# Expert products of a mixture-of-experts layer: accumulating into two or three PSUM banks in turn

## The chip, the cores and the metric

The kernel runs on one core of one Trainium2 chip. The metric is the device time of one execution in microseconds (us). The kernel before took 3293.16 us, the median of three runs (3285.25, 3293.16, 3296.31). A trace of one further execution, taken by the hardware profiler, is what the profile and all rows below come from.

## The reference

One layer of an encoder on two request groups of 1024 and 2048 tokens with 1024 channels, all in fp32: RMSNorm, a token mixer (2-D Fourier transform for one half of the channels, banded attention for the other), a projection, and then the part that matters here, a mixture of 16 experts in which every expert chooses its tokens (128 of the first group, 256 of the second, 384 slots in all):

```python
aff = softmax(t @ w_router)
gates, idx = top_k(aff.T, cap)
xe = t[idx]
hid = silu(einsum('ecd,edf->ecf', xe, w_gate)) * einsum('ecd,edf->ecf', xe, w_up)
ye = einsum('ecf,efd->ecd', hid, w_down) * gates[..., None]
out = zeros.at[idx].add(ye)
```

w_gate, w_up and w_down are 16 matrices of 1024 x 1024 each. A final RMSNorm follows.

## The kernel before

The stages run one after the other: projection in, Fourier, attention, projection out, routing, experts, final norm. The change is in the expert stage alone (`experts`), which takes about half of the time.

**Precision.** Each fp32 operand is split into a high part (fp32r) and the rest, a low part. A product is three matmuls into the same PSUM bank: high x high, high x low, low x high (`three_pass`, lines 103 to 107). ScalarE makes the high parts and VectorE the low ones, by subtraction.

**Chunks.** The weights of an expert come in six chunks n of 1024 rows x 512 columns (2 MB): gate half 0, up half 0, gate half 1, up half 1, down half 0, down half 1. SP loads a chunk into one of three raw buffers when the low split of the chunk three before it is done (`load`). `split_hi` (L1149, ScalarE) and `split_lo` (L1154, VectorE) turn it into high and low parts, in four parts of two k rows each, into one of two buffers. So chunk n+1 can be split once chunk n-1 has been multiplied; chunk 1 of an expert waits for the end of the expert before (`d_mm`).

**Gate and up products (n = 0 to 3).** Eight PSUM banks exist. Chunk n fills banks 0 to 3 (gate) or 4 to 7 (up), one bank for each group j of 128 hidden columns: 8 k steps x 3 matmuls of 384 columns (the slots). When a bank is done, `f_mm` rises; ScalarE makes SiLU of the gate bank (L1478, `sg_done`), VectorE multiplies it with the up bank (L1556, `hid_done`), ScalarE makes the high part of that (L1468, `hidden_hi`), VectorE its low part (L1533, `hidden_lo`). `hid` has two buffers, so these steps go j by j. The one for the last j of an expert is `late`: it stands in the middle of `rows_hi` and `rows_lo`.

**Transposes.** After chunk 3, TensorE transposes the next expert's gathered rows (L1599), 24 transposes into the eight banks; bank k waits until SiLU or product has read it. ScalarE and VectorE make the high and low parts from there (`rows_hi` L1464, `rows_lo` L1509).

**Down product (n = 4, 5).** Token tiles st = 0 to 2 of 128 slots, a bank each (4 x half + st): 24 matmuls of 512 columns. `rows_read` makes tile st wait until rows_lo has read its bank. ScalarE scales the result into y (L1493) when `d_mm` rises; GpSimd adds y into x2 in memory (the scatter, L1440); y is one buffer, so half 1 waits for the scatter of half 0.

**Slot lists.** The list of the next expert's tokens is made meanwhile. VectorE makes a one-hot (L1516, six of them, the first two half as wide, one buffer), TensorE multiplies it with positions and gates into bank 7 (`slot_list`, L1580 and L1586: four or eight tiny matmuls). Before, list b follows group b of the chunks 0 and 1. `finish_list` (L1522 to L1529) reads bank 7 (`list_read`), which group j = 3 of chunk 1 then overwrites. GpSimd gathers the next rows from the list.

**Order.** Nothing plans at run time: each engine has its own list of instructions, written out in `expert` for that engine and run in order; a wait holds all that is behind it on its engine. A loop runs experts 0 to 14 (`more` is true), the last is written out once more without lists and transposes. TensorE's list is in lines 1612 to 1655, ScalarE's in 1472 to 1494, VectorE's in 1544 to 1571.

Of the kernel before, what the change touches and what calls it, by code (L numbers as in the profile page):

```python
# [31 lines left out]
P = 128  # L32
D = 1024
KT = D // P
# [14 lines left out]
SLOTS = sum(CAPS)  # L49
ST = SLOTS // P  # L50
# [1064 lines left out]
class ExpertWeights:  # L1115


    CPE, RAW, HL, PARTS, HC = 6, 3, 2, 4, 512
    KPP = KT // PARTS
# [223 lines left out]
def experts(nc, weights, ident_d, h2, x2, x2_left, left_in, pos_m, payload, onehot_row):  # L1343
# [4 lines left out]
    FT = HC // P  # L1348
    BATCH = 4
    NB = TT // BATCH  # L1350
    NB0 = SEQS[0] // P // BATCH
    SMAX = max(CAPS)
    ctx, sb, sem, ps = scope(nc, "p6")
    with ctx:
# [92 lines left out]
        @block.scalar  # L1447
        def _(act):
            def split_next(e, n, j, more):

                if not is_last_chunk(n, more):
                    if j == 0:
                        if n in (0, 5):
                            act.wait_ge(d_mm, e * (2 * ST) + (ST if n == 5 else 0))
                        else:
                            act.wait_ge(f_mm, e * (4 * FT) + n * FT)
                    weights.split_hi(act, e + (n + 1) // CPE, (n + 1) % CPE, j)

            def rows_hi(e, late):
                for k in range(KT):  # L1460
                    if k == KT // 2 and late:
                        hidden_hi(*late)
                    act.wait_ge(t_mm, e * KT + k + 1)
                    act.activation(xT_hi[:, k], ps[:, k, :SLOTS], ACT.Copy).then_inc(x_hi_done, 1)  # L1464

            def hidden_hi(e, half, j):
                act.wait_ge(hid_done, e * (2 * FT) + half * FT + j + 1)
                act.activation(hid_hi[:, half * FT + j], hid[:, j % 2], ACT.Copy).then_inc(hid_hi_done, 1)  # L1468

            rows_hi(0, None)  # L1470

            def expert(e, more):
                for half in range(2):
                    for j in range(FT):
                        split_next(e, 2 * half, j, more)
                        act.wait_ge(f_mm, e * (4 * FT) + 2 * half * FT + j + 1)
                        act.wait_ge(hid_done, e * (2 * FT) + (j + 1 if half else 0))
                        act.activation(sg[:, j], ps[:, j, :SLOTS], ACT.Silu).then_inc(sg_done, 1)  # L1478
                    for j in range(FT):
                        split_next(e, 2 * half + 1, j, more)  # L1480
                        if not late(half, j, more):
                            hidden_hi(e, half, j)
                if more:
                    rows_hi(e + 1, (e, 1, FT - 1))
                for half in range(2):
                    split_next(e, 4 + half, 0, more)
                    for st in range(ST):
                        split_next(e, 4 + half, st + 1, more)
                        if st == 0:
                            act.wait_ge(cur_done, e * 2 + 2)  # L1490
                            act.wait_ge(scattered, e * (32 * ST) + half * (16 * ST))
                        act.wait_ge(d_mm, e * (2 * ST) + half * ST + st + 1)
                        act.activation(y[:, st], ps[:, 4 * half + st], ACT.Copy,  # L1493
                                       scale=gate_cur[:, st]).then_inc(y_done[half], 1)

            over_experts(act, expert)

        @block.vector
        def _(dve):
            def split_next(e, n, j, more):  # L1500
                if not is_last_chunk(n, more):
                    weights.split_lo(dve, e + (n + 1) // CPE, (n + 1) % CPE, j)
# [40 lines left out]

            def expert(e, more):
                for half in range(2):
                    for j in range(FT):
                        if more and half == 0:
                            one_hots(e + 1, j)
                        split_next(e, 2 * half, j, more)
                    for j in range(FT):  # L1550
                        if more and half == 0 and FT + j < NB:
                            one_hots(e + 1, FT + j)
                        split_next(e, 2 * half + 1, j, more)
                        dve.wait_ge(f_mm, e * (4 * FT) + (2 * half + 1) * FT + j + 1)
                        dve.wait_ge(sg_done, e * (2 * FT) + half * FT + j + 1)
                        dve.tensor_tensor(hid[:, j % 2], ps[:, 4 + j, :SLOTS], sg[:, j], ALU.mult).then_inc(hid_done, 1)  # L1556
                        if not late(half, j, more):
                            hidden_lo(e, half, j)
                        if half == 0 and j == NB - FT - 1:
                            dve.wait_ge(list_done, e * 2 + 2)  # L1560
                            dve.wait_ge(scattered, e * (32 * ST))
                            dve.wait_ge(y_done[1], e * ST)
                            dve.tensor_copy(idx_cur[:, :], idx_next[:, :]).then_inc(cur_done, 1)
                            dve.tensor_copy(gate_cur[:, :], gate_next[:, :]).then_inc(cur_done, 1)
                            if more:
                                finish_list(e + 1)
                if more:
                    rows_lo(e + 1, (e, 1, FT - 1))
                for half in range(2):
                    for j in range(PARTS):  # L1570
                        split_next(e, 4 + half, j, more)
# [4 lines left out]
        def _(pe):  # L1576
# [32 lines left out]
            pe.wait_ge(ident_in, 16)  # L1609
            transpose_rows(0, True)  # L1610

            def expert(e, more):
                for n in range(4):
                    bank0 = 4 * (n % 2)
                    for j in range(FT):
                        if n == 0 and j == 0:
                            pe.wait_ge(y_done[0], e * ST)
                        elif n == 1 and j == 0:
                            pe.wait_ge(y_done[1], e * ST)
                        elif n == 1 and j == FT - 1 and more:  # L1620
                            pe.wait_ge(list_read, e + 2)
                        elif n == 2:
                            pe.wait_ge(sg_done, e * (2 * FT) + j + 1)
                        elif n == 3:
                            pe.wait_ge(hid_done, e * (2 * FT) + j + 1)
                        for k in range(KT):
                            if j == 0 and k % KPP == 0:
                                pe.wait_ge(w_lo_done, e * (CPE * PARTS) + n * PARTS + k // KPP + 1)
                            if n == 0 and j == 0:
                                pe.wait_ge(x_hi_done, e * KT + k + 1)  # L1630
                                pe.wait_ge(x_lo_done, e * KT + k + 1)
                            f = slice(j * P, (j + 1) * P)
                            last = three_pass(pe, ps[:, bank0 + j, :SLOTS], w_hi[:, n % HL, k, f], w_lo[:, n % HL, k, f],
                                              xT_hi[:, k], xT_lo[:, k], k == 0, k == KT - 1)
                        last.then_inc(f_mm, 1)
                        if more and n * FT + j < NB:
                            slot_list(e + 1, n * FT + j)
                if more:
                    transpose_rows(e + 1, False)
                for half in range(2):  # L1640
                    n = 4 + half
                    for st in range(ST):
                        if more:
                            rows_read(e + 1, 4 * half + st)
                        else:
                            pe.wait_ge(hid_done if half else sg_done, e * (2 * FT) + FT + st + 1)
                        for k in range(KT):
                            if st == 0 and k % KPP == 0:
                                pe.wait_ge(w_lo_done, e * (CPE * PARTS) + n * PARTS + k // KPP + 1)
                            if half == 0 and st == 0:  # L1650
                                pe.wait_ge(hid_lo_done, e * (2 * FT) + k + 1)
                            s = slice(st * P, (st + 1) * P)
                            last = three_pass(pe, ps[:, 4 * half + st], hid_hi[:, k, s], hid_lo[:, k, s],
                                              w_hi[:, n % HL, k], w_lo[:, n % HL, k], k == 0, k == KT - 1)
                        last.then_inc(d_mm, 1)

            over_experts(pe, expert)

# [162 lines left out]
```

## Time and profile before

| | |
|---|---|
| median of three runs | 3293.16 us |
| profiled execution | 3280.8 us, span 3278.9 us |
| mean granted TensorE clock | 0.947 of full speed |
| busy over the span | TensorE 2931.8 us (89%), VectorE 1455.7 (44%), ScalarE 1218.0 (37%), GpSimd 308.0 (9%) |
| expert stage | gate/up matmuls from 1540.6 to 3162.0 us, down from 1611.6 to 3194.5 |
| DMA | 427.11 MB, mean 130 GB/s |

A row of a timeline has the start in us from the start of the span, the duration in us, the engine, the line of the source, the operation, what it writes and reads, and its shape. Matmuls are pipelined: the duration of one reaches over the start of the next, so what a matmul costs in a stream is the distance between two starts. Busy time counts overlapping matmuls once. PE is TensorE, PEld its weight loads, DVE VectorE, ACT ScalarE, POOL GpSimd.

### The profile page before, as it was taken

How to read it: one execution, taken by the hardware profiler on the slowest of the kernel's cores; microseconds unless marked ns; L12 is line 12 of the kernel's file. 1: busy time of each engine (PE TensorE's matmuls, PEld its weight loads, DVE VectorE, ACT ScalarE, POOL GpSimd, SP SyncE). 2: the span in 40 equal slices, each digit the busy share in tenths (PEclk: the TensorE clock that was granted, in tenths of full speed). 3: DMA queues.
4: the chain of work that ended last, by engine and by line, in shares of the span. 5: the costliest groups of instructions: out<-in, count | busy, mean ns of one | idle time of the engine just before them, and what ended most of it. 6: DMA issues, size and time to landing. Idle time of an engine off the chain costs nothing. (4 is left out here: it accounts for less than half of the span.)

```text
span 3278.9 us, 44111 instructions
## 1 busy us (share of the span) xinstructions
PE 2931.8 (89%) x15447; PEld 2497.2 (76%) x15447; DVE 1455.7 (44%) x2897; ACT 1218.0 (37%) x2079; POOL 308.0 (9%) x256
## 2 busy tenths in 40 slices
PE   7999967687889799953999999999999999999990
PEld 5888866543344588843999999999999999999990
DVE  3122146365565233346454444444444444544334
ACT  3122134365666222211343443334433433434324
POOL 0000000011111000000111110111101111111100
PEclk9999988887999899976999999999999999999995
DMA  5121124233223344431445454454445544455428
GB/s 165 64 86 72 43 67 144 65 107 107 84 82 87 130 154 153 154 137 46 158 157 155 139 161 151 149 155 147 156 141 157 166 147 134 154 166 153 144 76 300
DMA packets 252843, 427.11 MB, mean 130 GB/s; under 512 B 12491, under 2 KB 97516, under 8 KB 252284
## 3 DMA queue, kind: packets, MB, share of 16 engines
q1 hardware_dynamic: 225980, 355.13, 31.4%
q0 software_dynamic: 26816, 71.38, 9.4%
q8 instruction: 27, 0.44, 0.1%
q14 instruction: 20, 0.16, 0.0%
HBM read 332.95 MB, written 93.52 MB: 130 GB/s over the span
## 5 line engine op out<-in xcount | busy, mean ns | idle before, releaser
L1154 DVE TENSOR_TENSOR we_lo<-we_raw,we_hi 128x1024 fp32r<-128x1024 f32 x384 | 467.3, 1224 | 603.6 <-ACT we_hi L1149 603.1
L105 PE MATMUL p_psum<-p_xT_hi,we_hi 128*128 128x384 f32 x2048 | 693.0, 338 | 0.0
L107 PE MATMUL p_psum<-p_xT_hi,we_lo 128*128 128x384 f32 x2048 | 685.3, 335 | 0.0
L106 PE MATMUL p_psum<-p_xT_lo,we_hi 128*128 128x384 f32 x2048 | 685.0, 334 | 0.0
L1149 ACT ACTIVATE we_hi<-we_raw 128x1024 fp32r<-128x1024 f32 x384 | 401.1, 1056 | 6.1 <-DMA we_raw<-w_gate 5.9
L106 PEld LDWEIGHTS p_psum<-p_xT_lo,we_hi 128*128 128x128 f32 x2048 | 384.7, 188 | 0.6
L105 PEld LDWEIGHTS p_psum<-p_xT_hi,we_hi 128*128 128x128 f32 x2048 | 384.4, 188 | 0.6
L107 PEld LDWEIGHTS p_psum<-p_xT_hi,we_lo 128*128 128x128 f32 x2048 | 384.4, 188 | 0.0
L105 PE MATMUL p_psum<-we_hi,p_hid_hi 128*128 128x512 f32 x768 | 300.2, 391 | 0.0
L107 PE MATMUL p_psum<-we_hi,p_hid_lo 128*128 128x512 f32 x768 | 299.0, 389 | 0.0
L106 PE MATMUL p_psum<-we_lo,p_hid_hi 128*128 128x512 f32 x768 | 298.8, 389 | 0.0
L1468 ACT ACTIVATE p_hid_hi<-p_hid 128x384 fp32r<-128x384 f32 x128 | 67.7, 529 | 340.7 <-DVE p_hid L1556 340.7
L1493 ACT ACTIVATE p_y<-p_psum,p_gate_cur 128x512 f32<-128x512 f32 x96 | 66.0, 688 | 331.6 <-PE p_psum L107 201.4
L1478 ACT ACTIVATE p_sg<-p_psum 128x384 f32<-128x384 f32 x128 | 63.0, 492 | 287.7 <-PE p_psum L107 287.5
L1440 POOL DMA_INDIRECT x_left<-p_y,p_idx_cur x48 | 83.2, 1733 | 917.0 <-issue 839.3
L105 PE MATMUL p_psum<-p_h_hi,p_w_hi 128*128 128x512 f32 x432 | 168.9, 391 | 0.0
L105 PE MATMUL p_psum<-wo_hi,p_m_hi 128*128 128x512 f32 x384 | 155.0, 404 | 14.9 <-DVE p_m_lo L1046 14.9
L106 PE MATMUL p_psum<-p_h_lo,p_w_hi 128*128 128x512 f32 x432 | 168.1, 389 | 0.0
L107 PE MATMUL p_psum<-p_h_hi,p_w_lo 128*128 128x512 f32 x432 | 168.1, 389 | 0.0
L107 PEld LDWEIGHTS p_psum<-we_hi,p_hid_lo 128*128 128x128 f32 x768 | 144.2, 188 | 30.2
L106 PEld LDWEIGHTS p_psum<-we_lo,p_hid_hi 128*128 128x128 f32 x768 | 144.2, 188 | 29.5
L105 PEld LDWEIGHTS p_psum<-we_hi,p_hid_hi 128*128 128x128 f32 x768 | 144.2, 188 | 29.3
(211 smaller groups left out, 4482.3 us busy)
## 6 DMA issues: line engine op xcount, KB each, us to landing
we_raw<-w_gate SPq DMA_DIRECT2D x32, 2048.0 KB, 7.7
we_raw<-w_up SPq DMA_DIRECT2D x32, 2048.0 KB, 8.0
we_raw<-w_down SPq DMA_DIRECT2D x32, 2048.0 KB, 7.9
zT<-p_z SPq DMA_DIRECT2D x54, 256.0 KB, 2.0
p_x<-x POOLq DMA_DIRECT2D x6, 2048.0 KB, 8.2
p_q_raw<-zT SPq DMA_DIRECT2D x96, 128.0 KB
p_m_raw<-mixT SPq DMA_DIRECT2D x24, 512.0 KB, 4.4
p_x<-x SPq DMA_DIRECT2D x24, 512.0 KB, 5.0
```

The lines of the kernel that those rows point to most:

```text
L105: pe.matmul(out, lhi, rhi, start=first, stop=False)
L106: pe.matmul(out, lhi, rlo, start=False, stop=False)
L107: return pe.matmul(out, llo, rhi, start=False, stop=last)
L1149: act.activation(self.hi[:, n % self.HL, ks], self.raw[:, n % self.RAW, ks], ACT.Copy).then_inc(self.hi_done, 1)
L1154: dve.tensor_tensor(self.lo[:, n % self.HL, ks], self.raw[:, n % self.RAW, ks], self.hi[:, n % self.HL, ks].bitcast(F32), ALU.subtract).th ...
L1440: pool.indirect_dma_start(out=x2[half], out_offset=bass.IndirectOffsetOnAxis(ap=idx_cur[:, st:st + 1], axis=0), in_=y[:, st, :], in_offset ...
L1468: act.activation(hid_hi[:, half * FT + j], hid[:, j % 2], ACT.Copy).then_inc(hid_hi_done, 1)
L1478: act.activation(sg[:, j], ps[:, j, :SLOTS], ACT.Silu).then_inc(sg_done, 1)
L1493: act.activation(y[:, st], ps[:, 4 * half + st], ACT.Copy, scale=gate_cur[:, st]).then_inc(y_done[half], 1)
```

## The change

Three things change in the expert stage.

- Gate and up products: two column groups go together. In each k step the three passes of group `pair` and of group `pair + 1` alternate, so each matmul writes another bank than the one before. The waits of both groups stand ahead of the pair (`enter`), and both finish at its end. Lists 0 and 2 follow the pairs of chunk 0; lists 1, 3, 4 and 5 are put between k steps (`list_at`).
- Down product: k is the outer loop. Each pass goes over the three token tiles. The three `rows_read` waits stand ahead of the half, and the three tiles finish together.
- ScalarE and VectorE follow: all four splits of a chunk first, then the four SiLUs or products; ScalarE's four splits ahead of the three y of a half.

```diff
@@ -1471,21 +1471,23 @@
 
             def expert(e, more):
                 for half in range(2):
+                    for j in range(PARTS):
+                        split_next(e, 2 * half, j, more)
                     for j in range(FT):
-                        split_next(e, 2 * half, j, more)
                         act.wait_ge(f_mm, e * (4 * FT) + 2 * half * FT + j + 1)
                         act.wait_ge(hid_done, e * (2 * FT) + (j + 1 if half else 0))
                         act.activation(sg[:, j], ps[:, j, :SLOTS], ACT.Silu).then_inc(sg_done, 1)
+                    for j in range(PARTS):
+                        split_next(e, 2 * half + 1, j, more)
                     for j in range(FT):
-                        split_next(e, 2 * half + 1, j, more)
                         if not late(half, j, more):
                             hidden_hi(e, half, j)
                 if more:
                     rows_hi(e + 1, (e, 1, FT - 1))
                 for half in range(2):
-                    split_next(e, 4 + half, 0, more)
+                    for j in range(PARTS):
+                        split_next(e, 4 + half, j, more)
                     for st in range(ST):
-                        split_next(e, 4 + half, st + 1, more)
                         if st == 0:
                             act.wait_ge(cur_done, e * 2 + 2)
                             act.wait_ge(scattered, e * (32 * ST) + half * (16 * ST))
@@ -1543,27 +1545,29 @@
 
             def expert(e, more):
                 for half in range(2):
+                    for j in range(PARTS):
+                        split_next(e, 2 * half, j, more)
+                    if more and half == 0:
+                        for b in range(FT):
+                            one_hots(e + 1, b)
+                    for j in range(PARTS):
+                        split_next(e, 2 * half + 1, j, more)
+                        if more and half == 0 and j < NB - FT:
+                            one_hots(e + 1, FT + j)
+                    if half == 0:
+                        dve.wait_ge(list_done, e * 2 + 2)
+                        dve.wait_ge(scattered, e * (32 * ST))
+                        dve.wait_ge(y_done[1], e * ST)
+                        dve.tensor_copy(idx_cur[:, :], idx_next[:, :]).then_inc(cur_done, 1)
+                        dve.tensor_copy(gate_cur[:, :], gate_next[:, :]).then_inc(cur_done, 1)
+                        if more:
+                            finish_list(e + 1)
                     for j in range(FT):
-                        if more and half == 0:
-                            one_hots(e + 1, j)
-                        split_next(e, 2 * half, j, more)
-                    for j in range(FT):
-                        if more and half == 0 and FT + j < NB:
-                            one_hots(e + 1, FT + j)
-                        split_next(e, 2 * half + 1, j, more)
                         dve.wait_ge(f_mm, e * (4 * FT) + (2 * half + 1) * FT + j + 1)
                         dve.wait_ge(sg_done, e * (2 * FT) + half * FT + j + 1)
                         dve.tensor_tensor(hid[:, j % 2], ps[:, 4 + j, :SLOTS], sg[:, j], ALU.mult).then_inc(hid_done, 1)
                         if not late(half, j, more):
                             hidden_lo(e, half, j)
-                        if half == 0 and j == NB - FT - 1:
-                            dve.wait_ge(list_done, e * 2 + 2)
-                            dve.wait_ge(scattered, e * (32 * ST))
-                            dve.wait_ge(y_done[1], e * ST)
-                            dve.tensor_copy(idx_cur[:, :], idx_next[:, :]).then_inc(cur_done, 1)
-                            dve.tensor_copy(gate_cur[:, :], gate_next[:, :]).then_inc(cur_done, 1)
-                            if more:
-                                finish_list(e + 1)
                 if more:
                     rows_lo(e + 1, (e, 1, FT - 1))
                 for half in range(2):
@@ -1609,32 +1613,48 @@
             pe.wait_ge(ident_in, 16)
             transpose_rows(0, True)
 
+            list_at = {(0, 2, 3): 1, (1, 0, 1): 3, (1, 0, 4): 4, (1, 0, 6): 5}
+
+            def enter(e, n, j, more):
+
+                if n == 0 and j == 0:
+                    pe.wait_ge(y_done[0], e * ST)
+                elif n == 1 and j == 0:
+                    pe.wait_ge(y_done[1], e * ST)
+                elif n == 1 and j == FT - 1 and more:
+                    pe.wait_ge(list_read, e + 2)
+                elif n == 2:
+                    pe.wait_ge(sg_done, e * (2 * FT) + j + 1)
+                elif n == 3:
+                    pe.wait_ge(hid_done, e * (2 * FT) + j + 1)
+
             def expert(e, more):
                 for n in range(4):
                     bank0 = 4 * (n % 2)
-                    for j in range(FT):
-                        if n == 0 and j == 0:
-                            pe.wait_ge(y_done[0], e * ST)
-                        elif n == 1 and j == 0:
-                            pe.wait_ge(y_done[1], e * ST)
-                        elif n == 1 and j == FT - 1 and more:
-                            pe.wait_ge(list_read, e + 2)
-                        elif n == 2:
-                            pe.wait_ge(sg_done, e * (2 * FT) + j + 1)
-                        elif n == 3:
-                            pe.wait_ge(hid_done, e * (2 * FT) + j + 1)
+                    for pair in range(0, FT, 2):
+                        for j in (pair, pair + 1):
+                            enter(e, n, j, more)
                         for k in range(KT):
-                            if j == 0 and k % KPP == 0:
+                            if pair == 0 and k % KPP == 0:
                                 pe.wait_ge(w_lo_done, e * (CPE * PARTS) + n * PARTS + k // KPP + 1)
-                            if n == 0 and j == 0:
+                            if n == 0 and pair == 0:
                                 pe.wait_ge(x_hi_done, e * KT + k + 1)
-                                pe.wait_ge(x_lo_done, e * KT + k + 1)
-                            f = slice(j * P, (j + 1) * P)
-                            last = three_pass(pe, ps[:, bank0 + j, :SLOTS], w_hi[:, n % HL, k, f], w_lo[:, n % HL, k, f],
-                                              xT_hi[:, k], xT_lo[:, k], k == 0, k == KT - 1)
+                                pe.wait_ge(x_lo_done, e * KT + max(k + 1, 2))
+                            first, second = (slice(j * P, (j + 1) * P) for j in (pair, pair + 1))
+                            one, two = (ps[:, bank0 + j, :SLOTS] for j in (pair, pair + 1))
+                            hi, lo, start, stop = w_hi[:, n % HL, k], w_lo[:, n % HL, k], k == 0, k == KT - 1
+                            pe.matmul(one, hi[:, first], xT_hi[:, k], start=start, stop=False)
+                            pe.matmul(two, hi[:, second], xT_hi[:, k], start=start, stop=False)
+                            pe.matmul(one, hi[:, first], xT_lo[:, k], start=False, stop=False)
+                            pe.matmul(two, hi[:, second], xT_lo[:, k], start=False, stop=False)
+                            done = pe.matmul(one, lo[:, first], xT_hi[:, k], start=False, stop=stop)
+                            last = pe.matmul(two, lo[:, second], xT_hi[:, k], start=False, stop=stop)
+                            if more and (n, pair, k) in list_at:
+                                slot_list(e + 1, list_at[n, pair, k])
+                        done.then_inc(f_mm, 1)
                         last.then_inc(f_mm, 1)
-                        if more and n * FT + j < NB:
-                            slot_list(e + 1, n * FT + j)
+                        if more and n == 0:
+                            slot_list(e + 1, pair)
                 if more:
                     transpose_rows(e + 1, False)
                 for half in range(2):
@@ -1644,15 +1664,20 @@
                             rows_read(e + 1, 4 * half + st)
                         else:
                             pe.wait_ge(hid_done if half else sg_done, e * (2 * FT) + FT + st + 1)
-                        for k in range(KT):
-                            if st == 0 and k % KPP == 0:
-                                pe.wait_ge(w_lo_done, e * (CPE * PARTS) + n * PARTS + k // KPP + 1)
-                            if half == 0 and st == 0:
-                                pe.wait_ge(hid_lo_done, e * (2 * FT) + k + 1)
-                            s = slice(st * P, (st + 1) * P)
-                            last = three_pass(pe, ps[:, 4 * half + st], hid_hi[:, k, s], hid_lo[:, k, s],
-                                              w_hi[:, n % HL, k], w_lo[:, n % HL, k], k == 0, k == KT - 1)
-                        last.then_inc(d_mm, 1)
+                    for k in range(KT):
+                        if k % KPP == 0:
+                            pe.wait_ge(w_lo_done, e * (CPE * PARTS) + n * PARTS + k // KPP + 1)
+                        if half == 0:
+                            pe.wait_ge(hid_lo_done, e * (2 * FT) + k + 1)
+                        hi, lo, start, stop = w_hi[:, n % HL, k], w_lo[:, n % HL, k], k == 0, k == KT - 1
+                        for st in range(ST):
+                            pe.matmul(ps[:, 4 * half + st], hid_hi[:, k, st * P:(st + 1) * P], hi, start=start, stop=False)
+                        for st in range(ST):
+                            pe.matmul(ps[:, 4 * half + st], hid_hi[:, k, st * P:(st + 1) * P], lo, start=False, stop=False)
+                        for st in range(ST):
+                            last = pe.matmul(ps[:, 4 * half + st], hid_lo[:, k, st * P:(st + 1) * P], hi, start=False, stop=stop)
+                            if stop:
+                                last.then_inc(d_mm, 1)
 
             over_experts(pe, expert)
 
```

## Rows read from the trace of the kernel before

**Rows 1.** Page, slices: busy tenths of TensorE in 40 equal slices.

```profile
PE   7999967687889799953999999999999999999990
```

**Rows 2.** One expert's stretch: length, then each engine's busy us (count), clock, DMA share, GB/s.

```profile
2162.80:2266.50 103.70, 103.70 (x594) 97.10 (x593) 48.24 (x61) 40.66 (x56) 14.03 (x9) 1.00 0.49 152
```

**Rows 3.** Waits, 1609.1 to 3164.5 us: who, for whom; total us, times, longest.

```profile
PEld p_psum L1586 <- issue: 11.0, 70, 0.2
```

**Rows 4.** Timeline of TensorE: around a slot list, a group change, the transposes.

```profile
2166.82 0.34 PE L107 MATMUL p_psum<-p_xT_hi,we_lo 128*128 128x384 f32 x1
...
2167.04 0.24 PE L1586 MATMUL p_psum<-payload,p_onehot 128*128 x4
...
2167.40 0.34 PE L106 MATMUL p_psum<-p_xT_lo,we_hi 128*128 128x384 f32 x1
...
2226.90 0.33 PE L107 MATMUL p_psum<-p_xT_hi,we_lo 128*128 128x384 f32 x1
2227.07 0.33 PE L105 MATMUL p_psum<-p_xT_hi,we_hi 128*128 128x384 f32 x1
...
2231.23 2.78 PE L1599 MATMUL p_psum<-p_ident,p_xe 128*128 128x128 f32 x24
2233.77 0.47 PE L105 MATMUL p_psum<-we_hi,p_hid_hi 128*128 128x512 f32 x1
```

**Rows 5.** Timeline of TensorE: end of the first token tile of a down product.

```profile
2239.09 0.39 PE L107 MATMUL p_psum<-we_hi,p_hid_lo 128*128 128x512 f32 x1
2239.32 0.39 PE L105 MATMUL p_psum<-we_hi,p_hid_hi 128*128 128x512 f32 x1
```

**Rows 6.** Timeline of TensorE in the Fourier stage: first and last of ten matmuls.

```profile
599.80 0.39 PE L105 MATMUL p_psum<-p_tab_hi,p_w_hi 128*128 128x512 f32 x1
...
601.84 0.39 PE L105 MATMUL p_psum<-p_tab_hi,p_w_hi 128*128 128x512 f32 x1
```

**Rows 7.** Timeline around an expert's start: TensorE's last down matmul, then ScalarE.

```profile
2162.58 0.39 PE L107 MATMUL p_psum<-we_hi,p_hid_lo 128*128 128x512 f32 x1
...
2157.79 0.69 ACT L1493 ACTIVATE p_y<-p_psum,p_gate_cur 128x512 f32<-128x512 f32 x1 [8.52 <-DMA x_left<-p_y,p_idx_cur]
...
2159.32 0.68 ACT L1493 ACTIVATE p_y<-p_psum,p_gate_cur 128x512 f32<-128x512 f32 x1
2159.89 1.06 ACT L1149 ACTIVATE we_hi<-we_raw 128x1024 fp32r<-128x1024 f32 x1
2163.01 0.69 ACT L1493 ACTIVATE p_y<-p_psum,p_gate_cur 128x512 f32<-128x512 f32 x1 [2.05 <-PE p_psum L107]
...
2165.01 1.06 ACT L1149 ACTIVATE we_hi<-we_raw 128x1024 fp32r<-128x1024 f32 x1
```

**Rows 8.** Timeline of VectorE: low splits, the second one-hot, the read of bank 7.

```profile
2132.76 2.35 DVE L1154 TENSOR_TENSOR we_lo<-we_raw,we_hi 128x1024 fp32r<-128x1024 f32 x2
...
2166.10 1.22 DVE L1154 TENSOR_TENSOR we_lo<-we_raw,we_hi 128x1024 fp32r<-128x1024 f32 x1 [3.29 <-ACT we_hi L1149]
2167.43 0.69 DVE L1516 TENSOR_TENSOR p_onehot<-onehot_row,pos_m 128x512 bf16<-128x512 bf16 x1
...
2191.36 0.17 DVE L1522 COPY p_found<-p_psum 128x15 f32<-128x15 f32 x1
```

**Rows 9.** Timeline of VectorE: hidden products, their low parts, the low parts of rows.

```profile
2227.36 0.56 DVE L1556 TENSOR_TENSOR p_hid<-p_psum,p_sg 128x384 f32<-128x384 f32 x1 [0.83 <-PE p_psum L107]
2228.51 0.56 DVE L1533 TENSOR_TENSOR p_hid_lo<-p_hid,p_hid_hi 128x384 fp32r<-128x384 f32 x1 [0.59 <-ACT p_hid_hi L1468]
...
2231.52 0.56 DVE L1556 TENSOR_TENSOR p_hid<-p_psum,p_sg 128x384 f32<-128x384 f32 x1 [0.83 <-PE p_psum L107]
...
2234.15 0.55 DVE L1533 TENSOR_TENSOR p_hid_lo<-p_hid,p_hid_hi 128x384 fp32r<-128x384 f32 x1
2234.62 1.95 DVE L1509 TENSOR_TENSOR p_xT_lo<-p_psum,p_xT_hi 128x384 fp32r<-128x384 f32 x4
```

**Rows 10.** One stretch of attention, columns as in rows 2.

```profile
946.40:949.80 3.40, 2.16 (x12) 1.36 (x11) 1.38 (x6) 2.53 (x6) 0.33 (x1) 1.00 0.14 46
```

## The prediction

> **What bounds the kernel now.** I read the page's slices first: from slice 20 of 40 on TensorE stands at 9 in every slice but the last [rows 1]. Next the busy times of one whole expert, 2162.8 to 2266.5 us: TensorE is busy all of its 103.7 us at granted clock 1.00, VectorE 48 and ScalarE 41 [rows 2]. Then the waits of the expert stage: nearly all belong to GpSimd, VectorE and ScalarE; what TensorE's side shows is 70 short waits before the small list products, 11 us in 1555, put down to issue [rows 3]. So the stage is one unbroken stream of matmuls, and anything that delays TensorE is paid in full, at each expert. The stream is 384 matmuls of 384 columns, 144 of 512, 24 transposes and six slot lists. I count starts, not durations, since durations overlap: 0.173 us from start to start at 384 columns, 0.227 at 512 [rows 4, 5]. 384 x 0.1733 + 144 x 0.2267 + 2.54 (transposes, 2231.23 to 2233.77) = 101.7 us. A list of four matmuls adds 0.23 us (2166.82 to 2167.40 is 0.58, where two starts alone would be 0.35), one of eight somewhat more, say 0.3; two and four of them are 1.7 us. That makes 103.4 of 103.7 us. Removing waits can thus win at most 0.3 us per expert, 5 us in 16.
>
> **Part 1, the new order of matmuls.** Number, columns and weight loads stay. At full clock, 2.4 GHz, 384 columns are 160.0 ns and 512 are 213.3, so each matmul spends 13.3 ns over its columns. If writing the same bank twice in a row were the reason, that is the prize: 528 x 16 = 8448 matmuls x 13.3 ns = 112 us. The kernel before already changes bank at the end of every column group and token tile, so the trace answers. At 2227.07 the last column group of the last gate/up chunk begins, after 24 matmuls into another bank (the stream ends at 2231.23, and 24 starts are 4.16 us): it starts 0.17 us after its predecessor, as all others do [rows 4]. In the down product the token tile changes at 2239.09/2239.32 (L107 to L105): the first tile's 24 starts of 0.227 us from 2233.77 end there, with 0.1 us for its waits. The step is 0.23 like the others [rows 5]. The Fourier stage changes bank every sixth matmul, and nine steps in a row, 599.80 to 601.84, take 2.04 us, 0.227 each [rows 6]. So changing bank is worth nothing here: 0, with bounds 0 and 112 us of gain, the value taken being the one three places show.
>
> The Trainium skill ("TensorE: Matmul & The Clock Gate", Back-to-back issue gap) gives a floor of 2.5 ns over the columns for full-clock matmuls. If the new order reached that floor, the gain would be an estimated 8448 x 10.8 ns = 91 us. The trace's stream stays at 13.3 ns across bank changes too, so it gives no reason to expect it.
>
> **Part 2, the expert's start.** Let X be the start of the first gate/up matmul (2162.81, one step after 2162.58). Before, only the last tile's y remains at X+0.2: 2163.01, 0.43 us after the start of its last matmul (2162.58). At 2165.01, 2.00 later and with a table load between, follows the first high split [rows 7]. After, the three tiles end 0.23 us apart, at the very end: y at X-0.25, +0.32, +0.89 (0.57 from 2159.32 to the next). The first high split is 2.00 after the last y: X+2.89. VectorE's first low split comes 1.09 after that (2165.01 to 2166.10), X+3.98, and the four follow at 1.13 (two in 2.35 us, 1.22 each) [rows 8]. Before, the first one-hot was made ahead of these splits; now it stands behind all four: X+8.5, done X+9.2 with its 0.69 us. TensorE ends its first pair at X+48 x 0.1733 = X+8.3 and needs that one-hot for list 0. Everything behind it on TensorE's queue waits: **+0.9 us**. Bounds: 0.5 (splits of ScalarE hide part) and 1.3 (a further table load).
>
> **Part 3, the list before bank 7.** With list 0 at 9.2, pair 2 and list 1 end at X+18.0, and chunk 1 of the products begins at 18.3. ScalarE's splits of the next chunk start at some 19.2 (two SiLUs first), VectorE's first low split 1.09 later. One-hot 4 follows at 21.4, and list 4 is issued at 23.8 (five k steps of 1.04 us plus list 3). A one-hot starts 0.39 us after a list of four (2167.04, 2167.43), 0.5 after one of eight, and a wide one takes VectorE about as long as a split: 24.3 to 25.5 [rows 4, 8]. Then VectorE first makes two more low splits (to 27.8), copies index and gate and reads bank 7 (0.17 us, at 2191.36), done about 28.15. TensorE is at the group that writes bank 7 at 18.3 + 8.3 + three lists of 0.3 = 27.5: **+0.6 us**. Bounds 0.2 and 1.0. Before, TensorE reached that group at X + 7 groups x 4.16 + five lists, some 2193, over one us behind the read.
>
> **Part 4, transposes and the start of the down product.** Let E be the end of the gate/up stream (2231.23). Before, VectorE has one product left there (2231.52, 0.46 after the last matmul's start), and TensorE starts the down product at E+2.54, since it needs only the first rows_lo [rows 9]. After, columns 2 and 3 end together. The product for j=2 is at E+0.11, the low part at E+1.26 (1.15 after its product, with ScalarE's high part between: 2227.36 to 2228.51), the product j=3 at E+1.73. Transposes are hardly held: the last needs it at E+2.3 instead of 2.2. But rows_lo now begins at E+2.2 (0.47 as 2234.15 to 2234.62) at a pitch of 0.46 (four in 1.95 us), and the waits for banks 0, 1 **and** 2 all stand ahead of the first down matmul; the third is done at E+3.7. TensorE starts at E+3.75: **+1.2 us**; bounds 0.8 and 1.6.
>
> The Trainium skill ("Perfetto Trace Analysis", Matmuls) says that independent groups should rotate through banks so that emptying one overlaps the next group's products. That speaks against this change: groups now end in twos and threes. The rows above price what it means here.
>
> **At nothing.** The high splits of the next expert's chunk 0 stand ahead of the y that waits for the scatter (one was made behind it, at 2159.89); that frees ScalarE, but TensorE did not wait there. y of half 0 and its scatter end 0.7 us later; that scatter releases the next y at 2157.79, so at 2158.5 then, and the new first y wants it only at X-0.25, 4 us later. Were that cover gone, each us would move the start of the splits, which part 2 makes critical. SP's loads follow the low splits, which stay 10 us or more ahead of their use. The hidden parts are read later than before (k outermost).
>
> **Sum.** 0.9 + 0.6 + 1.2 = 2.7 us for each of the 15 experts with a successor, 40.5 us. The first has no y ahead, so 0.5 less; the last ends its y 0.7 later. 41 us, bounds 1.5 x 15 = 22 and 3.9 x 15 = 58. Against the profiled execution (3280.8 us, span 3278.9) this is 3322; the median of the runs lies 12.4 higher at 3293.2, so the time should be about 3334.
>
> **Rivals.** *A, the forecast*: three new waits, no gain from banks; 3334, own range 3315 to 3351; chance 0.70. *B, they cancel*: each matmul behind a changed bank saves some 5 ns (41 us / 8448 = 4.9 ns), which starts printed to 10 ns would barely show at a single change; 3293, within 0.3%; for it, only that single changes are not alternation; 0.12. *C, the bank turnaround is real*: it shows only when every neighbour changes, saving up to 13.3 ns; it decides from 4.9 ns on; in full -112 + 41 = -71, 3222; against it the Fourier stage; 0.10. *D, the clock*: the idle 1.2 us beside the transposes lets the granted clock fall to 1.2 GHz behind it. [...] Against it: in attention the clock reads 1.00 where TensorE is busy only 2.16 of 3.40 us [rows 10]; 0.08. The Trainium skill ("TensorE: Matmul & The Clock Gate", A second HAM failure mode: psum-queue depth-cycling) tells of a kernel whose clock swung because it idled briefly between groups as it cycled banks; by the rows above it would be D.
>
> **How the numbers follow.** 0.3%, 10 us, is what a measurement can tell from no change. Slower: A and D, 0.78; same: B, 0.12; faster: C, 0.10. The range leaves out C, half of B and the far end of D: 3297 to 3360.
>
> **What would show it.** Right: an expert's period of 106.4 instead of 103.7 us, idle time before list 0 put down to VectorE's one-hot, before the third group of chunk 1, and between the transposes and the down product; starts still 0.173 and 0.227 apart. Wrong: starts at 0.160 to 0.168 inside a pair (C or B), a granted clock below 1 in the expert stage (D), or a period that stays 103.7.

## The result and the profile after

The changed kernel took 3337.11 us (median of four runs, 3330.86 to 3343.13) against 3292.44 before (also the median of four): a ratio of 1.0138, 95% interval 1.0111 to 1.0165, so 44.7 us slower (37 to 54). The forecast was 3334 and slower.

In the page's slices TensorE looks as full as before; the loss is too small for tenths. The line answers to [rows 1]:

```profile
PE   7999968697988799935999999999999999999990
```

A stretch as long as one expert shows it (columns as in [rows 2]): 107.0 us instead of 103.7, the same clock, and for the first time TensorE is idle, 2.2 us.

```profile
2192.90:2299.90 107.00, 104.79 (x595) 97.37 (x594) 46.58 (x60) 39.77 (x57) 14.51 (x9) 1.00 0.48 147
```

The waits of the expert stage, 1620 to 3200 us, name three engines' work that holds TensorE (who <- for whom: total us, times, longest). Before, this view had no line that begins with PE, only issue before the lists [rows 3]:

```profile
PE p_psum L1674 <- DVE p_xT_lo L1511: 15.4, 15, 1.0
PE p_psum L1590 <- DVE p_onehot L1518: 11.9, 14, 1.0
...
PE p_psum L1646 <- DVE p_found L1524: 4.9, 14, 0.4
```

Three timelines of one expert each show one of them. First the expert's start, ScalarE, then VectorE, then TensorE. Splits and table load stand behind all three y; the one-hot behind four splits; the list behind the one-hot, with its four small products drawn out to 0.55 us [rows 7, 8 and 4]:

```profile
2297.62 1.85 ACT L1495 ACTIVATE p_y<-p_psum,p_gate_cur 128x512 f32<-128x512 f32 x3 [10.69 <-PE p_psum L1678]
2299.49 1.28 ACT L1149 ACT_TABLE_LOAD   x1
2300.78 3.90 ACT L1149 ACTIVATE we_hi<-we_raw 128x1024 fp32r<-128x1024 f32 x4
...
2301.88 4.63 DVE L1154 TENSOR_TENSOR we_lo<-we_raw,we_hi 128x1024 fp32r<-128x1024 f32 x4 [13.12 <-ACT we_hi L1149]
2306.42 0.68 DVE L1518 TENSOR_TENSOR p_onehot<-onehot_row,pos_m 128x512 bf16<-128x512 bf16 x1
...
2306.22 0.18 PE L1584 MATMUL p_psum<-p_zeros,onehot_row 128*128 128x15 bf16 x1
2307.25 0.55 PE L1590 MATMUL p_psum<-payload,p_onehot 128*128 x4 [0.84 <-DVE p_onehot L1518]
```

Then bank 7, VectorE and TensorE: two splits run ahead of the read, and 0.67 us lie between two starts where 0.17 would do:

```profile
2323.85 2.35 DVE L1154 TENSOR_TENSOR we_lo<-we_raw,we_hi 128x1024 fp32r<-128x1024 f32 x2
...
2326.26 0.16 DVE L1524 COPY p_found<-p_psum 128x15 f32<-128x15 f32 x1
...
2325.81 0.34 PE L1651 MATMUL p_psum<-p_xT_hi,we_lo 128*128 128x384 f32 x1
2326.48 0.44 PE L1646 MATMUL p_psum<-p_xT_hi,we_hi 128*128 128x384 f32 x1 [0.33 <-DVE p_found L1524]
```

And the transposes, TensorE and VectorE. The down product starts 3.91 us after them, not 2.54; two hidden products stand ahead of rows_lo where one did [rows 4 and 9]:

```profile
2261.24 2.89 PE L1603 MATMUL p_psum<-p_ident,p_xe 128*128 128x128 f32 x24
2265.15 0.70 PE L1674 MATMUL p_psum<-we_hi,p_hid_hi 128*128 128x512 f32 x2 [1.03 <-DVE p_xT_lo L1511]
...
2261.35 0.56 DVE L1568 TENSOR_TENSOR p_hid<-p_psum,p_sg 128x384 f32<-128x384 f32 x1 [4.99 <-PE p_psum L1650]
2262.49 0.56 DVE L1535 TENSOR_TENSOR p_hid_lo<-p_hid,p_hid_hi 128x384 fp32r<-128x384 f32 x1 [0.59 <-ACT p_hid_hi L1468]
2262.97 0.55 DVE L1568 TENSOR_TENSOR p_hid<-p_psum,p_sg 128x384 f32<-128x384 f32 x1
2263.44 1.94 DVE L1511 TENSOR_TENSOR p_xT_lo<-p_psum,p_xT_hi 128x384 fp32r<-128x384 f32 x4
```

Going through the starts of one expert and summing what each exceeds its usual step by, the two kernels differ by 1.28 us at list 0, 0.61 at bank 7 and 1.38 at the transposes and the down product: 3.27, the whole difference of the periods. Inside a pair and across the three tiles the starts remain 0.173 and 0.227 us apart.

The profiled execution lasted 3339.7 us, 59 more than that of before. Some 49 of these lie in the expert stage (1654.3 us before, 1702.9 now, from the start of the first gate matmul to that of the last down matmul) and 9 ahead of it: the stage starts at 1549.8 instead of 1540.6. The code there is the same, and in the profiles below it starts anywhere from 1539.4 to 1556.2, so those 9 say nothing.

### The profile page after: what moved, and what is told of

Same layout as the page of the kernel before. It is cut to its first block and busy times, and to the rows that moved or that the text cites. A ratio compares the mean times of both kernels' runs of the same rounds, so it can differ in the third digit from the quotient of the medians.

```text
span 3337.8 us, 44160 instructions
## 1 busy us (share of the span) xinstructions
PE 2962.6 (89%) x15447; PEld 2506.3 (75%) x15447; DVE 1430.1 (43%) x2897; ACT 1203.9 (36%) x2079; POOL 316.0 (9%) x256
## 5 line engine op out<-in xcount | busy, mean ns | idle before, releaser
L1154 DVE TENSOR_TENSOR we_lo<-we_raw,we_hi 128x1024 fp32r<-128x1024 f32 x384 | 446.8, 1218 | 556.8 <-ACT we_hi L1149 554.7
L1149 ACT ACTIVATE we_hi<-we_raw 128x1024 fp32r<-128x1024 f32 x384 | 375.4, 1064 | 6.0 <-DMA we_raw<-w_gate 5.8
L1674 PE MATMUL p_psum<-we_hi,p_hid_hi 128*128 128x512 f32 x768 | 217.0, 391 | 15.4 <-DVE p_xT_lo L1511 15.4
L1678 PE MATMUL p_psum<-we_hi,p_hid_lo 128*128 128x512 f32 x768 | 215.8, 389 | 0.0
L1676 PE MATMUL p_psum<-we_lo,p_hid_hi 128*128 128x512 f32 x768 | 215.8, 389 | 0.0
L1495 ACT ACTIVATE p_y<-p_psum,p_gate_cur 128x512 f32<-128x512 f32 x96 | 59.1, 687 | 359.1 <-PE p_psum L1678 337.2
```

What stands on the lines that cost most here:

```text
L1149: act.activation(self.hi[:, n % self.HL, ks], self.raw[:, n % self.RAW, ks], ACT.Copy).then_inc(self.hi_done, 1)
L1154: dve.tensor_tensor(self.lo[:, n % self.HL, ks], self.raw[:, n % self.RAW, ks], self.hi[:, n % self.HL, ks].bitcast(F32), ALU.subtract).th ...
L1674: pe.matmul(ps[:, 4 * half + st], hid_hi[:, k, st * P:(st + 1) * P], hi, start=start, stop=False)
L1676: pe.matmul(ps[:, 4 * half + st], hid_hi[:, k, st * P:(st + 1) * P], lo, start=False, stop=False)
L1678: last = pe.matmul(ps[:, 4 * half + st], hid_lo[:, k, st * P:(st + 1) * P], hi, start=False, stop=stop)
```

## The experiments

"Period" is the distance between the transposes of successive experts, the median of 13 in each profile (the two ahead of them are left out: the first is shorter, and the second is the first whole expert). In the kernel before the 13 lie within 0.1 us of each other, in the changed one within 0.25; that is finer than the times. Ratios are to the kernel before, with 95% intervals; those of one group shared its runs.

| kernel | period, us | ratio |
|---|---|---|
| before | 103.68 | 1 |
| changed | 106.97 | 1.0138 (1.0111 to 1.0165) |
| e1, same bank | 107.09 | 1.0146 (1.0130 to 1.0162) |
| e2, down order alone | 103.93 | 1.0011 (1.0001 to 1.0022) |
| e3, pairs alone | 105.32 | 1.0082 (1.0064 to 1.0100) |
| e4, three waits away | 103.90 | 1.0015 (1.0002 to 1.0027) |
| e5, one-hot first | 105.71 | 1.0084 (1.0057 to 1.0112) |
| e6, list read early | 106.37 | 1.0122 (1.0093 to 1.0152) |
| e7, last chunk by groups | 105.83 | 1.0108 (1.0082 to 1.0134) |
| e8, all waits away | 103.68 | 1.0000 (0.9988 to 1.0012) |

**e1: the order kept, the bank not changed.**

```diff
-one, two = (ps[:, bank0 + j, :SLOTS] for j in (pair, pair + 1))
+one = two = ps[:, bank0 + pair + (k >= KT // 2), :SLOTS]
...
-pe.matmul(ps[:, 4 * half + st], ...)
+pe.matmul(ps[:, 4 * half + k // 3], ...)
```

> The changed kernel with its order, waits and semaphores kept, but neighbouring matmuls write one bank again: both groups of a pair write the first group's bank for k 0 to 3 and the second's for k 4 to 7; the three token tiles of a down half write one bank for k 0 to 2, the next for 3 to 5, the third for 6 and 7 (this mixes the sums, so part of the computation is changed). Theory W (banks worth nothing, three waits cost 3.27 us per expert): starts stay 0.173 and 0.227 us apart, period of an expert 106.9 to 107.0 us as in the changed kernel, time 3337 +- 8, about 1.4% over before. Theory M (alternation saves something, the waits cost more than they look): longer than the changed kernel; with 5 ns per matmul 2.6 us per expert, period 109.6, time about 3379.

The sums are mixed here, but the order, the waits and the sizes are those of the changed kernel. The ratio is too, and undisturbed experts take the same 106.9 to 107.0 us. TensorE's stream in a pair now writes one bank and steps by 0.173 all the same: without the longest and shortest twentieth of the steps, the mean step from 1700 to 3100 us is 173.5 ns at 384 columns and 226.7 at 512, in this kernel, the changed one, e8 and the one before alike. Six of the 13 periods were longer, 107.4 to 109.3. In them ScalarE's y began late, because the scatter of half 0 landed late (the waits name the scatter six times here, twice in the changed kernel; why it is late is told below, at nothing), and the one-hot and list 0 went late with it. Two of the six (109.3 and 109.1) also hold a fall of the clock (below), which no theory had asked of this kernel.

**e2: the down product's order alone.** The kernel before with the new loops of the down product and ScalarE's four splits ahead of the three y.

> The kernel before with only the down product's new order (k outermost, three token tiles in turn, ScalarE's four splits ahead of the three y); gate and up products, lists and VectorE's order as before. Theory W: no list wait (the first one-hot is ahead of the splits), at E only one hidden product is left, so the third rows_lo ends at about E+2.54 and the down product starts at E+2.6 to 2.7: +0.1 us. Period 103.7 to 103.9, time 3293 +- 6, same as before. Theory M: 144 alternating starts save up to 13.3 ns each, 1.9 us per expert (5 ns: 0.7 us): period 101.8 to 103.0, time 3262 to 3282, starts below 0.227.

Period +0.25, of which the start of the down product is 0.235: its first matmul starts 0.264 us behind the last transpose, before 0.028. That is more than the 0.1 us expected. 144 matmuls per expert change bank at every step and save nothing.

**e3: the pairs alone.** The changed kernel with the down product and ScalarE's y of before.

> The changed kernel with only the gate/up part: the down product and ScalarE's y and splits as before. Theory W: y ends 0.7 us earlier than in the changed kernel, so the wait before list 0 falls from 1.3 to 0.6 us; the wait before bank 7 stays 0.6; the down product needs only the first rows_lo, 0.93 us earlier than the third: 1.4 falls to 0.45. Together 1.65 us per expert: period 105.3, time 3317 (+0.75%). Theory M: 384 alternating starts save up to 13.3 ns each (5 ns: 1.9 us per expert): period 103.4 or less, time 3289 or less.

105.32 as theory W had it. The starts show 0.58 at list 0, 0.61 at bank 7, 0.45 at transposes and down product.

**e4: the three waits taken away by order.** e5, e6 and e7 together:

> The changed kernel with the three waits taken away by order: VectorE makes the first one-hot ahead of the four splits, reads bank 7 ahead of the last two splits of chunk 2, and the last gate/up chunk (n = 3) goes group by group again; chunks 0 to 2 in pairs and the down product k outermost stay. Theory W: what is left is at most 0.1 to 0.2 us at the start of the down product: period 103.8 to 103.9, time 3295 +- 6, same as before. Theory M: 432 of 528 matmuls per expert alternate; at 5 ns 2.2 us per expert: period 101.6, time 3260, faster than before.

The period is 103.90, the ratio 1.0015, with 432 of 528 matmuls alternating. No line that begins with PE is left in its waits; the 0.235 us of e2 are still there (2.776 us from the first transpose to the first down matmul, before 2.538).

**e5 to e7: one edit each to the changed kernel.**

```diff
+one_hots(e + 1, 0)            # e5: ahead of the four split_next of half 0
...
+finish_list(e + 1)            # e6: ahead of the last two split_next of chunk 2
...
+if n == 3: one group j after the other, as before   # e7
```

> The changed kernel with one edit: VectorE makes the first one-hot of an expert ahead of the four low splits. Theory W, each wait has its own cause: the wait before list 0 (1.28 us with its slow first products) goes, those before bank 7 (0.61) and at the down product (1.38) stay: period 105.7, time 3318 against the 3337 of the changed kernel, 0.8% over before. Rival P, the waits are one lag of VectorE that is only passed on: the next wait grows by what this one loses, period 106.9, 1.4% over before.

> The changed kernel with one edit: VectorE copies the index and reads bank 7 ahead of the last two splits of chunk 2 instead of behind them. Theory W: the wait before the group that writes bank 7 goes (0.61 us): period 106.35, 1.2% over before. Rival P: period 106.9.

> The changed kernel with one edit: the last gate/up chunk (n = 3) goes group by group, not in pairs. Theory W: of the 1.38 us around transposes and down product 0.23 are left, as in the kernel with the down order alone: period 105.8, 0.9% over before. With the two edits before, the three gains add up to 3.04 us, what the kernel with all of them gained. Rival P: period 106.9, or a gain that overlaps the others, so that the three add up to more or less than 3.04.

The periods fall by 1.26, 0.60 and 1.14: 3.00 in sum, against 3.07 in e4. So the waits are separate and add up; none is passed on whole (rival P). In e6, for instance, the other two stand as they did (the same view of the waits):

```profile
PE p_psum L1592 <- DVE p_onehot L1518: 12.7, 14, 1.3
```

**e8: the last 0.2 us.** e4 with each tile's wait for its bank directly ahead of its first matmul.

> The kernel with the three waits taken away, and the wait of each token tile for its bank moved to stand directly ahead of that tile's first matmul. Theory W: the last 0.23 us at the down product go too: period 103.7, the same time as before within 0.1%; the new matmul order without waits is worth exactly nothing. Rival: alternation saves what the waits hid: faster than before.

A stretch as long as one expert (columns as in [rows 2]) has TensorE busy for all of its 103.70 us at full clock, as before:

```profile
2133.20:2236.90 103.70, 103.70 (x595) 97.06 (x593) 46.72 (x60) 39.86 (x56) 14.88 (x9) 1.00 0.50 152
```

Ratio 1.0000, interval 0.9988 to 1.0012: the new order of matmuls, freed from all its waits, is worth nothing (432 of the 528 matmuls of an expert alternate; chunk 3 goes by groups). It is no version that beats the one before.

**e9 and e10: what the 13 ns are.** Both read the upper halves of the fp32 operands of the down product as bf16, every second element.

```diff
+as_bf = lambda t, c: t.bitcast(BF16).rearrange('p (c two) -> p c two', two=2)[:, c, 1]
```

> The kernel before with its order, but the down product reads the upper halves of its fp32 operands as bf16 (stationary and moving; the product is coarser, so part of the computation is changed). It asks what the 13.3 ns over the columns are. If they belong to loading fp32 weights beside the stream, the starts of the 512-column matmuls fall from 0.227 to about 0.213 to 0.220 us, still with one bank 24 times in a row. If they belong to accumulating into the bank written last, they stay 0.227.

> The same with the new down order, so every neighbour writes another bank. If banks are worth nothing in bf16 either, the starts are those of the kernel with one bank. If the bank was hidden behind the fp32 weight load, they are shorter here than there.

Weight loads fell from 188 to 96 ns, the starts only from 227 to 225 ns with one bank (e9) and 226 with three (e10), medians over the expert stage. Neither half of the first expectation held: not the weight load, not the bank. e9's rows:

```profile
2144.93 0.39 PE L105 MATMUL p_psum<-we_hi,p_hid_hi 128*128 128x512 bf16 x1
...
2146.95 0.39 PE L105 MATMUL p_psum<-we_hi,p_hid_hi 128*128 128x512 bf16 x1
```

Nine steps in 2.02 us. e10 also kept ScalarE's order of before, one split of the next chunk between the y. That cost some 2 us per expert (period 105.89, against 103.93 in e2, which moved the splits, and 103.39 in e9): the y of half 1 waited for the scatter in all 15 experts and began 0.5 to 1.2 us after the first gate matmul, the splits between them went late, and the first chunk waited for its low parts.

```profile
PE p_psum L105 <- DVE we_lo L1154: 26.4, 30, 1.9
```

**e11 and e12: contiguous operands.** The down product's matmuls multiply columns of a constant bf16 table, side by side, so the down product itself is left out.

```diff
-... hid_hi[:, k, s], hid_lo[:, k, s], w_hi[:, n % HL, k], w_lo[:, n % HL, k] ...
+... flat[:, s], flat[:, k * P:(k + 1) * P], wide, wide ...   # wide = flat[:, 1024:1536]
```

> The kernel before with its order, but the down product's matmuls multiply 128 contiguous bf16 columns of a constant table by 512 others (the down product is left out by that). Both operands are then contiguous bf16. Rival R, the 13 ns come from how the operands are read: starts fall to 0.214 to 0.217 us. Rival S, they come with each change of weights: starts stay about 0.225.

> The same operands in the new down order (k outermost, three banks in turn, ScalarE's splits ahead of the y). Theory W: the starts of the kernel with one bank, whatever they are. Theory K, the bank costs something that the slower operands hid: shorter starts than there.

Now the steps are 216 ns (medians, at least 215), again with one bank (e11) and with three (e12, here in groups of three, 1.94 us for nine):

```profile
2232.58 0.38 PE L105 MATMUL p_psum<-payload 128*128 128x512 bf16 x1
...
2233.22 0.38 PE L105 MATMUL p_psum<-payload 128*128 128x512 bf16 x1
```

```profile
2228.11 0.81 PE L1657 MATMUL p_psum<-payload 128*128 128x512 bf16 x3
...
2230.05 0.81 PE L1657 MATMUL p_psum<-payload 128*128 128x512 bf16 x3
```

Rival R held: of the 13.3 ns some 11 went with operands of 2 bytes side by side. The single executions took 3263.5 and 3261.0 us beside 3284.9 of the kernel before, one execution of each. What in the reading costs it stays open: e11 differs from e9 in the step of the moving operand, in that of the weights, and in that it reads the same 512 columns every time.

## Why the prediction was right

**No gain from banks.** It rested on three places of the trace where the bank changes without a shorter step. e1 (same order, one bank) and e8 (432 of 528 matmuls alternate, no wait) settle it from both sides, and e11 and e12 repeat it where the 13 ns are nearly gone. Rivals B and C are out: B needed 4.9 ns per matmul, and e8's interval of +-0.12%, 4 us over 6912 alternating matmuls, allows 0.6 ns. The mean steps given at e1 agree to 0.1 ns.

**The expert's start.** With X the first gate/up matmul (2297.87 in the trace), the prediction had the first high split at X+2.89, the low splits from X+3.98, the one-hot at X+8.5 to 9.2. Measured: 2.91, 4.01, 8.55 to 9.23. The term was mis-sized in what follows: 0.9 said, 1.28 measured. The list starts 0.15 after the one-hot's end, and its four products then start 0.125 us apart, not 0.025, which is another 0.3.

**Bank 7.** Forecast: read done at X+28.15, TensorE due at 27.5, 0.6 late. Measured: read done at 28.55, TensorE due at 28.1 (0.17 after 2325.81), 0.50 late, and the step after it is 0.28 instead of 0.17: 0.61 together. The size came out right by luck in part: both ends were forecast about half a microsecond early, and the longer step behind the wait was not in the sum.

**The down product.** Forecast E+3.75, measured E+3.91 (E = 2261.24): 1.38 for 1.2. Each VectorE start (E+0.11, 1.26, 1.73, 2.20) was met to 0.01, and so was the end of the third rows_lo (E+3.68). What was mis-sized is the step behind it: TensorE started 0.24 us after that end, not 0.05. The fourth product holds the transposes into bank 7 by 0.11; that is hidden in the wait that follows.

**At nothing.** That ScalarE's high splits had to move was treated as a bonus; e10 shows that it was needed, some 2 us per expert without it. The scatter's slack was given as 4 us, taken from a kernel in which it lands 9.4 to 10.0 us after its start in every expert. In the changed kernel it takes 12.7 to 13.9 in each of the 15 experts with a successor, so nearly all of the slack is gone, and in two of them it released the y itself. SP's loads were put at nothing too, and they are the likely reason. ScalarE's four splits now stand ahead of the y, the low splits follow, and SP loads the next up chunk, 2 MB, already while the scatter is under way. The two rows are that load, before and after; the scatters began at 2148.18 and 2283.95, 14.3 and 5.0 us ahead of it:

```profile
2162.45 0.38 SPq L1138 DMA_DIRECT2D we_raw<-w_up  x1
...
2288.98 0.37 SPq L1138 DMA_DIRECT2D we_raw<-w_up  x1
```

The third of the three scatter DMAs, issued 4.3 us after the first, then takes 8.4 to 9.6 us to land, before 5.1 to 5.7. All 14 profiles fit: 9.2 to 10.0 us in the four kernels with the down order of before, 12.2 to 14.5 in the ten with the new one, and 8.9 to 9.4 in every last expert, which has no such load. (In e10 it is the gate chunk's load that starts, 0.1 us after the scatter, and all three parts land late.) No run moves the load alone, so the cause is argued and not shown. Where the scatter is latest list 0 pays: in e1 it was held for 1.03 us in an undisturbed expert and for up to 1.96 in a late one, 0.9 us more. The delay reached the one-hot, as the prediction said of an uncovered scatter.

**Sum.** 2.7 us per expert became 3.27, 41 us became some 49 in the stage; against the medians it is 44.7. So the time of 3334 came nearer to 3337 than its sum was: times of one kernel spread over 10 us and more. What the sum did not price is what a wait leaves behind it: a start 0.06 to 0.24 us after the release, and first steps that are longer than usual. Rival D did not happen here: the clock stayed 1.00 through the stage. How long a low clock would last, which the far end of D in the range needs, no row before the result had shown; where it fell in a later run it was half for 3.4 us and cost 1.5.

## What to carry to other kernels

Before reordering matmuls for their output bank, find places where the bank already changes and compare two starts; here they were equal, and a change at every step brought nothing either. Interleaving k groups makes them all end at once: what empties the first bank starts up to k-1 groups later, and everything queued behind that on the helper engines moves with it. On a saturated TensorE follow each helper queue from the moved semaphore to the next wait of TensorE: here that gave VectorE's starts within some hundredths of a microsecond at two of the three waits and within half a microsecond at the third, and the repair too, which is to put short work that TensorE waits for ahead of long work that it does not. Follow the DMA loads too: splits that move earlier let the next load start earlier, and here it then ran beside a scatter that had been alone.

## What the runs showed of the hardware

A wait cost more than its idle time: the four list products started 0.125 us apart after waiting, 0.025 in e5, where the wait is gone; a matmul of 384 columns was followed after 0.28 us instead of 0.17. The Trainium skill ("TensorE: Matmul & The Clock Gate", Wait — 56ns, not 53.3ns?) gives 25 ns as the floor between starts; the steps without a wait agree.

The clock can fall behind a pause of under 2 us. In e1 list 0 was held for 1.75 us in one expert, instead of 1.03. The granted clock then fell to half for 3.4 us (1.2 GHz instead of 2.4), and ten matmuls of 384 columns stepped by 0.32 us (two rows of the windows, columns as in [rows 2]):

```profile
2194.10:2197.50 3.40, 1.83 (x14) 1.64 (x13) 2.33 (x3) 2.15 (x3) 1.32 (x1) 1.00 0.92 117
2197.50:2200.90 3.40, 3.40 (x13) 3.40 (x12) 0.00 (x0) 0.00 (x0) 0.00 (x0) 0.51 1.04 355
```

It happened twice in that profile, behind holds of 1.75 and 1.55 us, and cost some 1.5 us each time on top: rival D, at another wait than forecast. But behind holds of 1.83, 1.96, 1.51 and 1.43 us in other experts of the same profile the clock stayed, as it did behind every hold of 1.03 us here and in the changed kernel. e10 is alike: the clock fell twice, behind steps of 2.13 and 1.91 us, and stayed behind others of up to 2.24. So the length of the pause alone does not decide it; what else does stays open.
